# Branch B's weights and the first gates go through a bf16 copy in DRAM; w_out blocks load one after the other

### What is the reference?

```python
u = rms_norm(x, norm_g)
aq, ak, av, ag, bq, bk, bv, bg, gm = split(u @ w_in)            # w_in 2048 x 10752
# A: 8 heads, two softmax maps a head (64 wide each), ALiBi, lambda-weighted difference
pA = softmax(aq1 @ ak1.T / 8 - slope * |i - j|) - lam * softmax(aq2 @ ak2.T / 8 - slope * |i - j|)
oa = rms_norm(pA @ av, a_subln_g) * 0.8 * silu(ag)
# B: 8 query heads, 2 key/value heads, normalised q and k with axial rotary positions
pB = softmax(rope(rms_norm(bq)) @ rope(rms_norm(bk)).T / sqrt(128))
ob = (pB @ bv) * silu(bg)
ga, gb = split(sigmoid(gm))
h = x + (ga * (oa @ w_proj_a) + gb * (ob @ w_proj_b)) @ w_out
out = rms_norm(h, final_g)
```

### What was edited?

There are three parts. In branch A, from tile 4 on, GpSimd's queue issues one quarter of a copy per tile, 84 in all for 21 blocks: w_in's blocks qB 1 to 7, kB 1, vB 1, gB 0 to 7, and the first ga, gb, yz and the second ga. Each quarter reads 128 x 512 float32 and writes bf16 into a new DRAM tensor; the ring then loads those blocks from there, without a cast. While the copies run, a ring load is issued ahead of the copy of the first tile at which its slot's last user is finished. The loads of the ring from the fifth on, up to the last before the gates, go as four DMAs each. In the output projection, w_out's block 2 waits for block 1 and for x's seventh tile, block 3 waits for block 2, and so does the load of the final gain (tmp<-fgb).

```diff
--- before.py
+++ after.py
@@ -34,7 +34,7 @@
 SEMS = ("pj", "sc", "pv", "nr", "ot",
         "nm", "ve", "ex", "em", "sq", "ln", "rs", "tw", "gt", "fn",
         "sm", "xb", "kv", "ns", "wn", "sg", "oc", "qd", "ep", "kp", "rp", "sw", "ro", "mm", "mg", "ad", "rd", "mz", "xt", "ud", "ua",
-        "dc0", "dc1", "dng", "drope", "dcid", "dvs0", "dvs1", "daug", "dk1", "dfg", "dlast") \
+        "dc0", "dc1", "dng", "drope", "dcid", "dvs0", "dvs1", "daug", "dk1", "dcp", "dfg", "dlast") \
     + tuple(f"dt{i}" for i in range(NPB)) \
     + tuple(f"dw{i}" for i in range(NW)) + tuple(f"dx{i}" for i in range(NX)) + tuple(f"do{i}" for i in range(NX)) \
     + tuple(f"dwo{i}" for i in range(4))
@@ -428,6 +428,10 @@
 WSLOT, WBEFORE = weight_slots()
 
 
+COPIED = [k for k in WORDER[:N_RING + NW] if k[0] in ("gB", "ga", "gb", "yz") or k[0] in ("qB", "kB", "vB") and k[1] > 0]
+COPY_T0 = 4
+
+
 def program(nc, known):
     def din(name, shape):
         return nc.dram_tensor(name, list(shape), F32, kind="ExternalInput").ap()
@@ -445,6 +449,8 @@
     kaug_d = din("kaug", [64, S])
     crope_d = din("crope", [128, 256])
     out_d = nc.dram_tensor("out", [S, D], F32, kind="ExternalOutput").ap()
+
+    wcopy_d = nc.dram_tensor("w_copy", [len(COPIED), 128, KC * 128], BF16).ap()
 
     stack = ExitStack()
     sems = {n: stack.enter_context(nc.semaphore("s_" + n)) for n in SEMS}
@@ -1196,6 +1202,16 @@
     def gpsimd_program(eng):
         pool = Eng(eng)
 
+        def weight_rows(key):
+            if key[0] == "yz":
+                return wp_d[key[2]]
+            return win_d[CHUNK[key[0]] + key[-1 if key[0] in ("ga", "gb") else 1]]
+
+        def copy_quarter(n):
+            key, j = COPIED[n // 4], n % 4
+            eng.dma_start(out=wcopy_d[n // 4][:, j * 512:(j + 1) * 512], in_=weight_rows(key)[:, j * 512:(j + 1) * 512]).then_inc(
+                *up("dcp", (key, j), 16))
+
         def ring(i):
             key = WORDER[i]
             slot = WSLOT[key]
@@ -1205,13 +1221,14 @@
                     pool.wait_ge(*of("pj", ("z" if b[0] == "yz" else b[0], 32 * b[1] + 2 * b[2] + 1)))
                 else:
                     pool.wait_ge(*of("pj", (b[0], b[1], 3)))
-            if key[0] == "yz":
-                src = wp_d[key[2]]
-            elif key[0] in ("ga", "gb"):
-                src = win_d[CHUNK[key[0]] + key[2]]
-            else:
-                src = win_d[CHUNK[key[0]] + key[1]]
-            eng.dma_start(out=WR[:, slot * 2048:(slot + 1) * 2048], in_=src).then_inc(*up("dw%d" % slot, key, 16))
+            src = wcopy_d[COPIED.index(key)] if key in COPIED else weight_rows(key)
+            if key in COPIED:
+                pool.wait_ge(*of("dcp", (key, 3)))
+            parts = 4 if NW <= i < N_RING else 1
+            n = 2048 // parts
+            for j in range(parts):
+                eng.dma_start(out=WR[:, slot * 2048 + j * n:slot * 2048 + (j + 1) * n], in_=src[:, j * n:(j + 1) * n]).then_inc(
+                    *up("dw%d" % slot, key if j == parts - 1 else (key, j), 16))
 
         def positions(dst, src, sem, key):
             for r0 in (0, 32):
@@ -1235,7 +1252,15 @@
             positions(KX[1][m], kaug_d, "dk1", m)
         pool.wait_ge(*of("xb", NB - 3))
         ring(3)
-        for i in range(4, len(WORDER)):
+        at = 4
+        for n in range(4 * len(COPIED)):
+            T = COPY_T0 + n
+            while WBEFORE[WORDER[at]][0] in ("k", "q", "v", "g") and DONE_ROW.get(WBEFORE[WORDER[at]] + (3,), -1) < 4 * T:
+                ring(at)
+                at += 1
+            pool.wait_ge(*of("wn", T))
+            copy_quarter(n)
+        for i in range(at, len(WORDER)):
             ring(i)
             if WORDER[i] == ("yz", 1, 3):
 
@@ -1244,7 +1269,10 @@
                         "p (k c) -> p k c", k=4)).then_inc(*up("dwo0", q, 16))
         pool.wait_ge(*of("pj", ("z", 63)))
         eng.dma_start(out=VR[:, 0:8192], in_=wout_d[1]).then_inc(*up("dwo1", 0, 16))
+        pool.wait_ge(*of("dwo1", 0))
+        pool.wait_ge(*of("dx%d" % ((NX - 1) % NX), ("E", NX - 1)))
         eng.dma_start(out=VR[:, 8192:16384], in_=wout_d[2]).then_inc(*up("dwo2", 0, 16))
+        pool.wait_ge(*of("dwo2", 0))
         eng.dma_start(out=KXR, in_=wout_d[3]).then_inc(*up("dwo3", 0, 16))
 
 
@@ -1292,6 +1320,7 @@
         for ts in range(4, NX):
             x_tile(ts)
         sp.wait_ge(*of("mg", 63))
+        sp.wait_ge(*of("dwo2", 0))
         eng.dma_start(out=FG, in_=fg_d[:, :]).then_inc(*up("dfg", 0, 16))
         for ts in range(NB):
             rows_ = slice(ts * 128, (ts + 1) * 128)
```

### What did one profiled run look like?

How to read it: one execution, slowest core, us unless ns; L and a number is a source line. 1 busy time by engine, 2 the same in 40 slices (tenths; PEclk the granted TensorE clock), 3 DMA queues, 4 the chain that set the end, 5 groups by cost and what they waited for, 6 DMA issues and landing times.

```text
span 2347.6 us, 36369 instructions; the slowest of 8 cores (2317.8 to 2347.6 us)
## 1 busy us (share of the span) xinstructions
PE 2241.8 (95%) x11952; PEld 1138.3 (48%) x11952; DVE 1228.1 (52%) x2150; ACT 1226.5 (52%) x2380; POOL 100.3 (4%) x178
## 2 busy tenths in 40 slices
PE   4899999999999999999998879999999999998998
PEld 2455555555555545554554444444444444443443
DVE  4677777777777788666765553122122122121433
ACT  5687878878788888677786764111111111111322
POOL 3000000000000000000000000000000100000000
PEclk9999999999999999999998999999999999999999
DMA  8666677576775657897899997444444644448372
GB/s 247 151 108 107 107 119 115 95 124 104 113 113 104 113 100 132 155 159 134 143 165 135 144 135 118 72 73 80 81 81 72 109 73 79 81 89 207 100 238 111
DMA packets 585046, 280.84 MB, mean 120 GB/s; under 512 B 558064, under 2 KB 558448, under 8 KB 578208
## 3 DMA queue, kind: packets, MB, share of 16 engines
q1 hardware_dynamic: 562016, 192.19, 42.6%
q0 software_dynamic: 22848, 86.32, 23.4%
HBM read 208.54 MB, written 16.78 MB: 96 GB/s over the span
## 4 chain that ended last, share of the span: by engine, by line
PE 81%; DMA 7%; DVE 5%; issue 4%; ACT 2%; DVEq 0%; ACTq 0%; SPq 0%
PE psB L591 24%; PE psB L722 9%; PE psA L722 9%; PE psA L652 8%; PE psB L624 8%; PE psA L740 5%; PE psB L740 5%; PE psA L771 4%; PE psA L674 4%; PE psB L771 4%; DMA wt<-p 3%; DMA p<-x 2%; ACT p L824 1%; DMA wt<-x 1%; DVE psB L1102 1%
## 5 line engine op out<-in xcount | busy, mean ns | idle before, releaser
L591 PE MATMUL psB<-u,wr 128*128 128x512 bf16 x3328 | 842.5, 381 | 11.1 <-DVE qx L1108 8.4
L824 ACT ACTIVATE p<-psA 128x1024 bf16<-128x1024 f32 x512 | 525.0, 1026 | 156.1 <-PE psA L652 96.4
L591 PEld LDWEIGHTS psB<-u,wr 128*128 128x128 bf16 x3328 | 320.7, 98 | 364.8 <-issue 23.0
L824 ACT ACTIVATE p<-psA,ssq 128x1024 bf16<-128x1024 f32 x256 | 285.7, 1116 | 145.9 <-PE psA L674 117.1
L652 PE MATMUL psA<-kx,qx 96*128 96x512 bf16 (+7 forms) x1216 | 313.3, 345 | 1.6 <-DVE kx L969 1.6
L722 PE MATMUL psB<-u,wr 128*128 128x512 bf16 x1024 | 228.1, 381 | 2.6 <-DVE p L1066 2.6
L722 PE MATMUL psA<-u,wr 128*128 128x512 bf16 x1024 | 226.4, 379 | 0.0
L652 PEld LDWEIGHTS psA<-kx,qx 96*128 96x128 bf16 (+1 forms) x1216 | 117.0, 98 | 108.0 <-issue 2.1
L1018 DVE TENSOR_TENSOR p<-p 128x2048 bf16<-128x2048 bf16 x128 | 156.9, 1225 | 13.3
L722 PEld LDWEIGHTS psB<-u,wr 128*128 128x128 bf16 x1024 | 100.6, 98 | 124.5 <-issue 5.0
L722 PEld LDWEIGHTS psA<-u,wr 128*128 128x128 bf16 x1024 | 100.2, 98 | 120.6
(11 more groups left out here) (190 smaller groups left out, 2554.8 us busy)
## 6 DMA issues: line engine op xcount, KB each, us to landing
wr<-w_in POOLq DMA_DIRECT2D x116, 512.0 KB, 6.0
wt<-x SPq DMA_DIRECT2D x16, 1024.0 KB, 7.4
wr<-w_proj POOLq DMA_DIRECT2D x32, 512.0 KB, 5.8
u<-x SPq DMA_DIRECT2D x10, 1024.0 KB, 6.7
out<-u SPq DMA_DIRECT2D x9, 1024.0 KB, 8.6
wt<-p SPq DMA_TRANSPOSE x256, 4.4
wr<-x SPq DMA_DIRECT2D x4, 1024.0 KB, 29.0
vr<-w_out POOLq DMA_DIRECT2D x2, 2048.0 KB, 28.5
```

Of the source, the lines that this page charges most:

```text
L591: r = eng.matmul(PS[BANK[x]][:, :], lhsT=w[:, kc, :], rhs=u_tokens(kc, x[2] * BS, BS), start=(kc == 0), stop=(kc == KC - 1))
L824: eng.activation(out=dst[:, half * 1024:(half + 1) * 1024], in_=pair(i), func=AF.Exp, scale=scale, accum_out=asum(T, m, half)).then_inc(*u ...
```

### How long did it take before?

| | before |
|---|---|
| median of 3 runs | 2344.97 us |
| lowest, highest | 2343.19, 2403.05 us |
| the profiled execution's own time | 2349.14 us |
| its span (slowest core, 5) | 2347.6 us |
| spans of the 8 cores | 2317.8 to 2347.6 us |
| PE busy | 2241.8 us, 95% |
| DVE, ACT, POOL busy | 1228.1, 1226.5, 100.3 us |
| ring loads from w_in, w_proj | 116 + 32, 512 KB written each |

### Did it help?

The edit saved 1.2% of the run time.

The kernel takes 2314.8 us in the median of 4 runs (2312.48 to 2319.2) beside 2344.08 us for the kernel before in the same session, ratio 0.9882, 95% interval 0.986 to 0.9903: about 28 us less by the ratio. Some executions of any kernel here run with one die at a lower clock; medians include them, ratios and times given one by one do not.

A forecast was written before the change was run, and what follows sets the result against it. The prediction took TensorE to bound the kernel nearly everywhere, except branch B, where DMA holds it up. It took 22 us (branch B) plus 10 us (output projection) off 2344.97 us, giving 2313 us, between 2288 and 2340.

The forecast's parts named there:

- the two places: Branch B and the output projection, where the prediction put gains of 22 us and 10 us.
- three steps: Branch B's gain of 22 us, copies going unseen in branch A, and ring loads in four parts helping transposes in branch B.
- Where the gain was looked for: Branch B, 1300 to 1460 us: TensorE busy 137.20 of 160 us, clock 0.94, DMA engines 0.94 busy, transposes late.
- The size of branch B's gain, 22 us: Branch B: a little over half of 31 us in one stretch, the rest of the branch as much again in small.
- the 31 us: Branch B's 160 us stretch: 22.8 us idle plus about 8 us for a clock of 0.94.
- the sum of 32 us: Whole kernel: 22 us from branch B plus 10 us from the output projection, off 2344.97 us.
- should go there unseen: Branch A: a quarter block copied per tile costs nothing, as DMA engines have about 0.28 free.
- a transpose does not stand behind a whole block: Branch B: ring loads in four parts let transposes through sooner; no size of its own within the 22 us.
- Output projection, 10 us: Start of output projection: removes the 8.0 us wait and most of the 2.8 us by which the first 64 products are slower.
- some 20 us sooner: Output projection: the fifth x tile, 49.16 us to arrive, comes this much earlier with only one w_out block beside it.
- 24 us each: Output projection: time for each later w_out block, 7 products of 3.45 us, held to be enough.

### Why was the prediction right on the sum and the two places, and wrong on three steps?

**The main cause.** Of about 28 us, the larger share comes from branch B, because its weight loads read bf16 copies and so hold up the transposes less. With the copies alone branch B's length fell from 516.0 to 496.3 us on the mean core (whole kernel: ratio 0.9906, 0.9873 to 0.9938). With the same copies made and not read it was 513.7 us. The ring's share of the 16 DMA engines in 1060 to 1400 us fell from 14.3 to 6.3%, beside transposes that fill 79%, and the longest landing of a transpose there, on core 5, from 15.2 to 8.0 us. The other share comes from w_out's blocks loading one after the other: alone it made the output projection 11.6 us shorter (ratio 0.993, 0.9892 to 0.9968).

**Where the gain was looked for.** The prediction took branch B as the one stage that the DMA holds up, from 137.20 of 160 us busy, a clock of 0.94 and waits behind transposes. That held. Stretches of 340 us on core 5, before and then after:

```profile
1060.00:1400.00 340.00, 312.07 (x1785) 171.37 (x1783) 210.47 (x452) 245.18 (x459) 5.95 (x11) 0.96 0.94 142
```

```profile
1060.00:1400.00 340.00, 329.03 (x1932) 182.00 (x1930) 228.37 (x492) 266.13 (x501) 21.81 (x39) 0.99 0.85 157
```

TensorE runs 1932 matmuls in place of 1785, at a granted clock of 0.99 in place of 0.96, with the DMA share at 0.85 in place of 0.94. In the chain that ended last, transposes were 23.6% of 1100 to 1440 us on this core, in pieces of up to 15 us; after, they are 8.2% of 1100 to 1410 us and the longest is 7.6 us. The longest pieces of that chain before, with the ring loads issued nearest to them, and then the longest after:

```profile
1303.89 13.65 DMA wt<-p
...
1365.12 14.96 DMA wt<-p
```

```profile
1300.45 0.53 POOL L1214 DMA_DIRECT2D wr<-w_in  x1 [40.82 <-PE psB L591]
...
1365.57 0.53 POOL L1214 DMA_DIRECT2D wr<-w_in  x1 [37.75 <-PE psB L591]
```

```profile
1350.96 7.61 DMA wt<-p
1362.41 6.55 DMA wt<-p
```

All six pieces over 7 us begin within 4 us of the issue of a ring load, and each of the six ring loads from 1200 to 1400 us has one. The five from 1100 to 1200 us have none. So the loss in branch B goes with single meetings of transposes with a float32 block, not with transposes that were slow throughout: their median landing is 4.5 us before and after.

The Trainium skill ("DMA: Bandwidth & Descriptors", section "SWDGE vs HWDGE vs iDMA") says that GpSimd's and SyncE's DMAs feed different internal queues of an engine, which serves them by turns. The trace of before agrees in so far as both slow down together: a ring load (GpSimd) landed 6.8 us after issue in 500 to 700 us and 9.8 us in 1060 to 1400 us, where transposes (SyncE) come thickest, and a transpose beside it landed after up to 15.2 us. No run here shows the turns themselves.

**The size of branch B's gain, 22 us: this step was mis-sized.** It was worked out as a little over half of the 31 us that idle time and a lower clock cost in a stretch of core 5, because transposes would go on filling most of the DMA time. They did, at 79%, and still nearly all of the loss went. Core 5's branch B fell from 530.5 to 497.3 us, 33.2 us; from the slowest core of before to the slowest after it is 31.7 us; on the mean core it is 18.6 us. Core 5 had the longest branch B of all, against a mean of 516.0 us, and the change brings all eight to nearly one length, 495.8 to 499.6 us.

That the sum of 32 us still gave 2313 us, close to the 2314.8 us measured, is luck in part. On the slowest cores too small a gain in branch B and a cost of copies taken as nothing cancel: 31.7 less 9.5 us is 22.2 us.

**Copies "should go there unseen" in branch A: this step failed on single cores, one of which set the time.** On the mean core little is lost: branch A ended at 908.7 us with the copies made and not read and at 910.9 us in the full change, against 907.7 to 909.9 us in the kernels without copies. But core 7, the slowest after, ended it 11.2 us later than before (917.3 against 906.1 us). The latest core of the other kernels with copies ended it at 912.6 us (copies not read), 913.9 us (full change, whole blocks), 917.6 us (copies alone) and 940.4 us (copies and parts without the last part, on a core granted a clock of 0.91); that of the kernels without copies never later than 911.5 us. The waits of core 7 in 146 to 320 us, and the longest piece of its chain there:

```profile
ACT p L830 <- DMA wt<-p: 14.8, 7, 7.2
...
PE psA L658 <- ACT p L830: 5.7, 2, 5.4
```

```profile
204.29 16.56 DMA wt<-p
```

Late transposes hold ScalarE, and it holds TensorE. On this core a quarter of a copy and a ring load were issued within 0.5 us of each other just before, at 198.55 and 199.05 us, and another quarter at 204.75 us. With the copies alone, the same core has such a piece, 14.95 us from 513.68 us, with a quarter and a ring load issued at 513.71 and 514.22 us. So this is the meeting that the copies take away in branch B, and in branch A they add to it. Whether starting the copies later, or keeping them apart from the ring loads, would avoid it was not tried.

**Loads in four parts, so that "a transpose does not stand behind a whole block": real, but not a term of this sum.** Alone, the parts shortened branch B by 8.6 us on the mean core (ratio 0.9964, 0.9919 to 1.0009), but a transpose still took up to 14.4 us to land on core 5, where it was 15.2 us before and 8.0 us with the copies. Beside the copies they add nothing: with whole blocks the full change measured 0.9868 (0.9842 to 0.9894) and 497.4 us for branch B, against 0.9882 and 497.4. Parts attack the same waits as the copies do, and the copies take nearly all of them: TensorE waited directly for no transpose in branch B on any core.

**Output projection, 10 us: held, at 11.1.** The fifth x tile, predicted some 20 us sooner, lands 27.9 us after issue (core 7) in place of 49.2 (core 5). The issues in the first part of the stage, after:

```profile
vr<-w_out POOLq DMA_DIRECT2D x1, 2048.0 KB, 22.7
p<-x SPq DMA_DIRECT2D x1, 1024.0 KB, 27.9
```

The later blocks were given 24 us each, and landed after 13.2 and 17.2 us on core 7; TensorE waits for w_out 1.8 us at most on any core. Of the two things held back, blocks 2 and 3 and the final gain, these runs do not tell which counts more.

### What carries over to other kernels?

Where one stage is short of DMA time and an earlier one is not, convert what the short stage will read while the earlier one runs. First price both sides by the queues' shares: here 14.3% fell to 6.3%, and the side that pays lost 1 to 3 us on the mean core, but 11 us on one core. Then look at the longest landing and not only at the median: 15.2 us beside 4.5 us was where the time went. A fix for queueing and a fix for the amount of traffic aim at the same wait, so test each alone and together before keeping both. And at the start of a stage, issue what is needed first and chain the rest behind it: three loads in a row, each used 24 us after the other, cost the first consumer 8 us when they went together.

### What did the runs show of the hardware?

The DMA share is not a measure of what is left. With the copies it read 0.99 in 146 to 320 us on core 5, and 1.06 in the full change with whole blocks, while TensorE was busy 173.19 and 173.27 of 174 us as before (173.24). At about the same share it also did lose time: in the full change it was busy 170.96 us on core 5 (share 0.98) and 167.56 us on core 7 (share 1.00). The transposes' share rose from 54.8 to 69.8% with as many bytes: packets take longer when they share, and that is counted too.

Cores 1, 3, 5 and 7 had a longer branch B before (520.3 to 530.5 us) than cores 0, 2, 4 and 6 (504.8 to 511.6), with equal work, and again in the two kernels that kept whole float32 loads (518.2 to 529.7 against 504.5 to 512.8). With bf16 loads the difference is under 4 us in the full change. In 1060 to 1400 us before, a ring load landed after 9.8 us on core 5 and after 7.7 us on core 4, and the longest transpose after 15.2 and 11.3 us. Why the odd cores are the slower ones stays open.

A ring block costs 4.4 us of all 16 engines when it is read as float32 (14.3% of 340 us for 11 blocks) and 1.8 us as bf16 (6.3% for 12), so more than half is saved where the bytes read are halved. Whether the rest is the cast or the company was not told apart: no kernel here read bf16 and float32 at equal bytes.
